# Moving the rounding of the gdn projection weights from VectorE to ScalarE in a six-layer fp32 block

**Profile.** The page is one execution under the profiler, slowest core; times in us unless marked ns, Lnnn a source line. Parts: engine busy times, 40 slices in busy tenths (PEclk is TensorE's granted clock), DMA queues, the critical chain, the costliest instruction groups (busy, mean ns, idle before and its releaser), DMA issues.

```text
span 2330.1 us, 33338 instructions
## 1 busy us (share of the span) xinstructions
PE 2213.6 (95%) x13185; PEld 1915.0 (82%) x13185; DVE 1527.5 (66%) x1923; ACT 873.9 (38%) x1160; POOL 407.5 (17%) x227
## 2 busy tenths in 40 slices
PE   7999999999999999999899999989889999978999
PEld 7988788898788788788798978869568997847998
DVE  7854744797754668645785285466567887367886
ACT  3344444331344322444314444432554333354332
POOL 6632000160000050000262300005120002330000
PEclk9999999999999999999999999999889999979999
DMA  7510565552565443655451056545115554403552
GB/s 213 176 37 25 193 190 189 167 186 64 167 193 182 160 161 97 199 187 174 145 181 55 1 173 194 183 145 165 51 51 173 190 182 134 154 6 114 190 188 91
DMA packets 265597, 333.67 MB, mean 143 GB/s; under 512 B 16492, under 2 KB 228593, under 8 KB 265473
## 3 DMA queue, kind: packets, MB, share of 16 engines
q1 hardware_dynamic: 265473, 331.93, 44.5%
HBM read 330.84 MB, written 1.05 MB: 142 GB/s over the span
## 4 chain that ended last, share of the span: by engine, by line
PE 85%; DVE 9%; ACT 3%; issue 2%; POOL 1%; DVEq 0%; POOLq 0%; ACTq 0%
PE bank L541 42%; PE bank L513 27%; PE bank L952 2%; PE bank L881 2%; PE bank L585 1%; PE bank L1009 1%; DVE w_hi L1931 1%; PE bank L575 1%; PE bank L732 1%; PE bank L940 1%; ACT w_hi L1459 1%; ACT mats L1413 1%; ACT xh L1413 1%; DVE w_lo L1933 1%; PE bank L838 1%
## 5 line engine op out<-in xcount | busy, mean ns | idle before, releaser
L1933 DVE TENSOR_TENSOR w_lo<-ring,w_hi 128x2048 fp32r<-128x2048 f32 (+3 forms) x297 | 561.9, 1893 | 328.5 <-ACT w_hi L1459 325.3
L1459 ACT ACTIVATE w_hi<-ring 128x2048 fp32r<-128x2048 f32 x204 | 385.5, 1890 | 463.2 <-PE bank L541 298.8
L1373 POOL TENSOR_TENSOR w_lo<-ring,w_hi 128x1536 fp32r<-128x1536 f32 (+3 forms) x71 | 277.1, 3903 | 1436.2 <-DVE w_hi L1931 1436.2
L541 PE MATMUL bank<-w_lo,xh 128*128 128x512 f32 x992 | 268.9, 393 | 1.5 <-POOL w_lo L1373 1.4
L541 PE MATMUL bank<-w_hi,xh 128*128 128x512 f32 x928 | 250.9, 392 | 10.6 <-ACT xh L1413 6.8
L513 PE MATMUL bank<-xh,w_lo 128*128 128x256 f32 (+2 forms) x1880 | 246.2, 284 | 5.0 <-POOL w_lo L1373 5.0
L541 PE MATMUL bank<-w_hi,xl 128*128 128x512 f32 x928 | 249.0, 390 | 0.0
L513 PE MATMUL bank<-xh,w_hi 128*128 128x256 f32 (+1 forms) x1816 | 242.7, 287 | 2.3 <-DVE w_hi L1931 2.3
L513 PEld LDWEIGHTS bank<-xh,w_lo 128*128 128x128 f32 (+2 forms) x1880 | 232.2, 188 | 8.0 <-issue 5.7
L513 PEld LDWEIGHTS bank<-xh,w_hi 128*128 128x128 f32 (+1 forms) x1816 | 229.9, 192 | 9.2 <-issue 5.5
L513 PE MATMUL bank<-xl,w_hi 128*128 128x256 f32 (+1 forms) x1816 | 237.2, 283 | 0.0
(11 more groups left out here) (310 smaller groups left out, 2605.6 us busy)
## 6 DMA issues: line engine op xcount, KB each, us to landing
ring<-in_ffn_w_in_dram SPq DMA_DIRECT2D x264, 512.0 KB, 4.5
ring<-in_ffn_w_down_dram SPq DMA_DIRECT2D x88, 512.0 KB, 4.3
ring<-in_gdn_w_in_dram SPq DMA_DIRECT2D x64, 512.0 KB, 5.2
ring<-in_ffn_w_out_dram SPq DMA_DIRECT2D x44, 512.0 KB, 4.2
ring<-in_w_in_dram SPq DMA_DIRECT2D x36, 512.0 KB, 4.6
ring<-in_hgrn_w_in_dram SPq DMA_DIRECT2D x32, 512.0 KB, 4.8
ring<-in_gla_w_in_dram SPq DMA_DIRECT2D x24, 512.0 KB, 4.2
ring<-in_gdn_w_out_dram SPq DMA_DIRECT2D x16, 512.0 KB, 4.0
```

What stands on the lines that cost most here:

```text
L541: m = nc.tensor.matmul(bank[:, 0:width], xin[:, k0 + k, rows_of], w[:, k, c * width:(c + 1) * width], start=(first and step == 0 and k == ...
L1373: g.tensor_tensor(w_lo[:, unit % RING, part], ring[:, unit % RING, part], high_part(unit)[:, part], ALU.subtract).then_inc(*pool_lo.tick())
L1459: nc.scalar.activation(high_part(u)[:, 0:n], ring[:, u % RING, 0:n], ACT.Copy).then_inc(*act_hi.tick())
L1933: v.tensor_tensor(w_lo[:, u % RING, 0:share], w[:, 0:share], high[:, 0:share], ALU.subtract).then_inc(*dve_lo.tick())
```

**Old kernel.**

- time, median of 3 runs: 2332.07 us (2331.16 to 2338.66)
- profiled execution, its own time: 2331.76 us
- span in the trace: 2330.1 us
- PE (matmul) busy: 2213.6 us, 95%
- DVE busy: 1527.5 us, 66%
- ACT busy: 873.9 us, 38%
- POOL busy: 407.5 us, 17%
- chain that ended last, by engine: PE 85%, DVE 9%, ACT 3%, issue 2%, POOL 1%
- mean granted clock of TensorE: 0.972

**Task.**

```python
def gated_deltanet(x, w_in, conv_w, a_log, dt_bias, norm_w, w_out):
    B, T, _ = x.shape
    p = x @ w_in
    qkv, z, b, a = jnp.split(p, [GDN_QKV, GDN_QKV + GDN_VAL, GDN_QKV + GDN_VAL + GDN_HEADS], axis=-1)
    qkv = jax.nn.silu(causal_depthwise_conv(qkv, conv_w))
    q, k, v = jnp.split(qkv, [GDN_KEY, 2 * GDN_KEY], axis=-1)
    q = l2_normalize(q.reshape(B, T, GDN_HEADS, GDN_DK)) * (GDN_DK ** -0.5)
    k = l2_normalize(k.reshape(B, T, GDN_HEADS, GDN_DK))
    ...
    o = chunk_gated_delta_rule(q, k, v, beta, g)
    o = gated_rms_norm(o, z.reshape(B, T, GDN_HEADS, GDN_DV), norm_w.astype(F32))
    return o.reshape(B, T, GDN_VAL).astype(x.dtype) @ w_out
```

**Change tried.** In gdn projections the high part of every unit is now made by ScalarE. Sizes, slots, the shares of the low part and the order of each engine's program stay the same.

```diff
             for n, (_, w, *_) in enumerate(units_in(kind)):
-                unit_plan(KT * w, "dve" if n >= HI else "act", 2 if n >= HI else 8 if layer else 4)
+                unit_plan(KT * w, "act" if n < HI or kind == "gdn" else "dve", 2 if n >= HI else 8 if layer else 4)
                 hi_slot.append((n - 1) % HI if n else EXTRA)
```

**After the run.** Run time went up by 0.97%.

| | before | after |
|---|---|---|
| time, median of 6 runs | 2330.65 us (2327.43 to 2338.66) | 2351.64 us (2346.78 to 2367.26) |
| ratio | | 1.0097, 95% interval 1.0069 to 1.0125 |
| span in the trace | 2330.1 us | 2344.8 us |

The change makes the kernel 21 us slower by the medians, 16 to 29 us by the interval.

The account below looks back on a forecast made before the run. The prediction took a ring of ScalarE and VectorE waits, 6.8 us a unit against 5.37, to bound the gdn projections. A 14 us stall in each of two layers, 28 us in all, gave 2360 us, range 2346 to 2374.

Parts of the forecast that it names:

- a ring of waits between two in-order queues: Gdn projections: ScalarE and VectorE wait for each other every unit, 6.8 us a unit against 5.37, losing 1.45 each.
- That freeing VectorE brings nothing: Gdn projections: taking the 1.22 us cast off VectorE for units 3 to 16 gains nothing, as ScalarE's queue is in order.
- The terms of the ring: Gdn projections, per unit: Silu 0.60, cast 1.89, low part and convolution 4.12, handing over about 0.2; 6.8 us together.
- The eight squares: Behind unit 8 of a gdn projection, the squares stand in the ring too, twice 2.20, adding 4.4 us.
- TensorE's pace: Layer 0 projection: TensorE ends unit 15 5.37 us after unit 14's end at 109.9, wanting unit 16 at 115.3.
- That only unit 16 is late: Layer 0 projection: unit 16's cast comes at 129.1 where TensorE wants it at 115.3, a stall of 14 us.
- Nothing of it was given back: After the projections: little of the 28 us is given back, since what follows needs units 15 and 16 and the norms.
- The same 14 us for layer 3: Layer 3's gdn projection has the same order as layer 0, so it stalls alike: 28 us in all.
- The other side, that the lead swallows the drift: Gdn projections: three units' lead and later slack absorb the delay, 2330 us; chances 0.03 faster, 0.04 within 0.3%.
- a lower clock in the stalls: Gdn projections: TensorE's clock could drop while it stalls, adding 10 us.

**Why the prediction was right in direction and size, and where its sum was wrong.**

**The main cause of the 21 us is a ring of waits between two in-order queues, as forecast.** The change left 2351.64 us against 2330.65. In the kernel after, ScalarE has the cast of unit n+3 behind the Silu of unit n-1, which waits for VectorE's convolution n-1; VectorE has its low part of unit n+3, which waits for that cast, ahead of the convolution of unit n. A round took 6.71 us, while TensorE needs 5.75 us a unit. With all casts left on ScalarE and only VectorE's low part moved behind its convolution, the kernel took 2333.65 us, a ratio of 1.0016 to the kernel before (interval 0.9994 to 1.0039). So neither the cast's length on ScalarE (1.89 us against 1.22) nor its load costs by itself anything that these runs can tell from nothing.

The Trainium skill, page PSUM — Partial Sum Buffer, section Engine vs sequencer instructions, calls the queues of ScalarE and VectorE strict FIFO; the traces agree. ScalarE was idle for 4.26 us ahead of its cast of unit 9 at 73.50 us, though that unit's load had been issued by 43.2 us, with 5.1 us to landing, and the slot of its high part was free, as TensorE went from unit 6 to unit 7 at 62.14 us.

**That freeing VectorE brings nothing: right.** In the window from 40 to 90 us VectorE was 48.64 us of 50 busy before, but TensorE never waited for it. After, VectorE was 31.65 us busy in the same window and TensorE did 369 matmuls in place of 419. The page Perfetto Trace Analysis of the Trainium skill, section Optimizing Scalar/DVE Operations, says that with VectorE saturated it may make sense to offload to ScalarE. Here VectorE was nearly full, and yet the offload, as it was ordered, cost 21 us; with VectorE's order changed neither a cost nor a gain could be measured.

**The terms of the ring: right within 3%.** The forecast added Silu, cast, low part and convolution to 6.8 us a round, and the round measured 6.71. The eight squares, forecast at 4.4 us, measured 4.3 (a round of 11.0 us). The Silu was read as 0.60 us off a read-out of a gate unit; that of the ring takes 0.63. The cast of unit 4 began at 39.73 and not at 41.2 us, because it came ahead of the table load (ACT_TABLE_LOAD, 1.28 us). So the last cast, of unit 16, ended at 126.6 us; the forecast was 129.1.

**TensorE's pace: wrong, and hidden by another miss.** The forecast took VectorE's 5.37 us as the time of a unit on TensorE, and had unit 15 end at 115.3 us. But 5.37 us is VectorE's own round in a stretch where it waits for nothing; in layer 3 of the kernel before its casts waited for TensorE nine times, for 2.7 us in all. A unit takes TensorE 5.75 us, and between units 14 and 15 it has 2.57 us of sums of squares. The chain of waits of the kernel before:

```profile
109.88 2.57 PE bank L838 x6
112.46 5.75 PE bank L513 x48
118.20 1.72 PE bank L838 x4
119.92 5.75 PE bank L513 x48
```

Unit 15 had ended there at 118.2 us and unit 16 had started at 119.9. By the step of the forecast, that unit 16 waits for the last cast and nothing before it is late, the stall would thus have been 126.6 - 119.9 = 6.7 us and not 14.

**That only unit 16 is late: wrong.** Unit 15 was late already. Its own cast ended at 119.89 us, 7.4 us behind its start in the kernel before, and TensorE wasn't there yet. It had begun unit 12 at 99.94 us, 10.1 us late, after a wait of 4.74 us for the cast, and took 7.97 us for it, at a granted clock of 0.69 (0.50, the lower level, in the first 4 us). Ahead of unit 15 two of its sums of squares waited for VectorE's convolution, which stands in the ring too, and so TensorE was through with them at 125.30 us only. Last, unit 15 uses the PSUM bank of unit 13, whose Silu stands behind the cast of unit 16 on ScalarE. TensorE's timeline in the kernel after:

```profile
121.98 1.02 PE L838 MATMUL bank<-ct,ones 128*128 128x512 f32 x2
122.84 1.02 PE L838 MATMUL bank<-yb,ones 128*128 128x512 f32 x2
124.17 1.13 PE L838 MATMUL bank<-yb,ones 128*128 128x512 f32 x2 [0.31 <-DVE pj L1897]
127.12 2.17 PE L513 MATMUL bank<-xh,w_hi 128*128 128x256 f32 x16 [1.82 <-ACT pj L1413]
```

Unit 15 started at 127.12 us, when the Silu of unit 13 had given its bank back, against 112.46 in the kernel before: 14.7 us. The bank adds only the last 1.82 us of these. That the last cast sets the time is right all the same, but through this bank and with two whole units behind it, not one. Nothing of it was given back, as forecast: TensorE's first transposition behind the projection came 14.9 us later (143.1 us against 128.2). That 14 forecast and 14.9 measured lie so close is luck: the last cast 2.5 us earlier and unit 16 wanted 4.6 us later make 7 us less, and that unit 15 already waits for that cast makes 8 us more.

**The same 14 us for layer 3: wrong, it cost 7.6 us in the trace of the kernel after.** From the first transposition of its input to the first behind its projection layer 3 took TensorE 125.7 us against 118.1. With ScalarE casting only layer 3 the kernel lost 5.9 us, with only layer 0 it lost 19.0. The rings are equally long: from the start of the cast of unit 4, with which the ring begins, to the end of that of unit 16, it is 86.9 us in layer 0 (39.73 to 126.58) and 86.6 us in layer 3 (1162.75 to 1249.37). What differs is how far TensorE is when the ring begins. In layer 0 ScalarE was held by one-time preparations, and TensorE, at its pace of before, would start unit 15 only 72.7 us after the cast of unit 4 began (112.46 - 39.73). In layer 3 that cast waited for nothing but TensorE's unit 1. It came 12.81 us behind the start of the projection, which is 1147.81 us in the trace of before, and unit 15 started there at 1227.76: 80.0 us. The 7.2 us between the two are the lead that layer 3 has more, and they match the difference of the two losses, 7.3 us. The forecast of 28 us was 7 us above the medians' 21.0 and 5.5 us above the 14.9 and 7.6 of the trace together, 22.5: layer 3 was 6.4 us too long in it and layer 0 0.9 us too short.

**The other side, that the lead swallows the drift: right to be given little.** In layer 3 the lead kept TensorE from waiting for a cast until unit 12, and not to the end. The forecast priced a lower clock in the stalls at 10 us more. In the kernel after one was seen at unit 12 of layer 0 (7.97 us for 5.75), and there it cost nothing of its own, since the sums behind it waited for VectorE's convolution anyway. With the eight squares moved behind the cast of unit 12, unit 15 of layer 0 took 7.50 us at a clock of 0.77 where it took 5.75 in the kernel before.

**What to carry to other kernels.**

Before moving an instruction to an idle engine, write down for both engines what stands ahead of it and behind it, and close the loop: the round of cross waits sets the pace, not the engine's busy share. If a loop closes, move the consumer's dependent instruction behind work that does not need it; here that one move gave back the loss, within what the runs can tell. The cost of such a loop is the time that its rounds take less the time that the main engine takes from the same start to the same point (here 86.9 us and 0.5 us for the bank, less 72.7, in layer 0). So take the lead and the main engine's own pace from each place, not the pace of the engine that follows it, and look also at the buffers that the delayed engine gives back.

**What the runs showed of the hardware.**

VectorE's low part (two SBUF inputs) and GpSimd's got in each other's way. With VectorE's low part moved behind its convolution, every second one of VectorE's took 2.60 us instead of 0.68. Its timeline, and then GpSimd's:

```profile
59.76 2.60 DVE L1933 TENSOR_TENSOR w_lo<-ring,w_hi 128x512 fp32r<-128x512 f32 x1
...
65.78 0.68 DVE L1933 TENSOR_TENSOR w_lo<-ring,w_hi 128x512 fp32r<-128x512 f32 x1
```

```profile
58.28 3.53 POOL L1373 TENSOR_TENSOR w_lo<-ring,w_hi 128x1536 fp32r<-128x1536 f32 x1 [2.51 <-ACT w_hi L1459]
62.39 3.52 POOL L1373 TENSOR_TENSOR w_lo<-ring,w_hi 128x1536 fp32r<-128x1536 f32 x1 [0.58 <-ACT w_hi L1459]
```

VectorE's ended 0.55 us after GpSimd's (62.36 against 61.81), about its own length. In the kernels before and after, where both start at once, GpSimd's takes 4.02 us and VectorE's 0.69. The Trainium skill, page SBUF — State Buffer, section Who interferes with whom, has it that such an operation of VectorE contends with GpSimd's reads; these numbers agree. The 1.9 us cost nothing there, as TensorE did its 419 matmuls from 40 to 90 us all the same.

TensorE's clock moved the time by about 7.8 us at a stroke in stages that the change does not touch: the inverse behind a gdn projection ran at full clock in one trace and at a mean of 0.69 to 0.89 in two windows of 20 us in another. By the traces this befell layer 3 in the kernel before and in both kernels with one layer changed, layer 0 in the kernel with the squares moved, and neither in the kernel after and in that with the low part moved. It isn't the only such place: with the low part moved, TensorE ran that stretch at full clock in both layers, and yet the rest of the kernel behind layer 3's projection took 1082.9 us, against 1078.8 in the kernel after. What triggers it was not settled. It is why a difference of two profiled spans (14.7 us) says less here than the two projections' own losses in the traces (22.5 us) or than the medians (21.0 us).
